# Branch projections as rounded halves and remainders in fp32r, in a hybrid recurrent decoder step

## What was changed

The branch tiles join the split stream: ScalarE and VectorE prepare them like the others, and TensorE runs 24 fp32r products for one where it ran eight fp32 products. The mixer's output is split too, in two pieces of two blocks each: ScalarE writes the rounded half over the mixer's gate blocks, which nothing reads any more, and VectorE writes the remainder in place of the output. A semaphore of its own counts each half, and `o_final` now counts blocks (four to a mixer). VectorE's final product of a mixer becomes two instructions of two blocks (the fourth mixer's four stay four). GpSimd clears `xt` ahead of two copies rather than after them, and one semaphore goes.

```diff
-SPLIT = [t for t, x in enumerate(PLAIN) if x[0] not in ("br", "pproj")]
+SPLIT = [t for t, x in enumerate(PLAIN) if x[0] != "pproj"]
...
+            split_set = [branch_split[:, 12 * ZW * q:12 * ZW * (q + 1)].rearrange("p (b w) -> p b w", w=ZW) for q in range(2)]
...
+        def o_high(n, k):
+            return split_set[n % 2][:, GATE0[n] + k, 0:TOK]
+        def o_low(n, k):
+            return split_set[n % 2][:, OUT0[n] + k, 0:TOK]
...
-                if kind == "br":
-                    pe.wait_ge(o_final, 4 * L + n + 1)
-                w = weights(x) if kind in ("br", "pproj") else None
+                w = weights(x) if kind == "pproj" else None
...
                 elif kind == "br":
+                    high, low = split_weights(t)
+                    m = 4 * L + n
                     for o in range(2):
                         bank_is_free(t, o)
                         for k in range(4):
-                            src = zblk(n, OUT0[n] + k)[:, 0:TOK]
-                            last = mm(bank(o)[:, 0:TOK], w[4 * o + k], src, start=k == 0, stop=k == 3)
+                            if b == 0 and o == 0 and k % 2 == 0:
+                                pe.wait_ge(o_high_ready, 4 * m + k + 2)
+                            mm(bank(o)[:, 0:TOK], high[4 * o + k], o_high(n, k), start=k == 0, stop=False)
+                            mm(bank(o)[:, 0:TOK], low[4 * o + k], o_high(n, k), start=False, stop=False)
+                        for k in range(4):
+                            if b == 0 and o == 0 and k % 2 == 0:
+                                pe.wait_ge(o_low_ready, 4 * m + k + 2)
+                            last = mm(bank(o)[:, 0:TOK], high[4 * o + k], o_low(n, k), start=False, stop=k == 3)
...
             def out_norm(L, n, slot):    # ScalarE
...
+                for k in range(0, 4, 2):
+                    act.wait_ge(o_final, 4 * m + k + 2)
+                    A(split_set[n % 2][:, GATE0[n] + k:GATE0[n] + k + 2, 0:TOK], zset[n % 2][:, OUT0[n] + k:OUT0[n] + k + 2, 0:TOK],
+                      ACT.Copy).then_inc(o_high_ready, 2)
                 if slot + 1 < NSLOT[n]:
                     fill(L, n, slot + 1)
...
                         last = stt(o4[:, b, :], o4[:, b, :], PVc("ssd_norm", b), rs4[:, b // 2, :], ALU.mult, ALU.mult)
+                        if b % 2:
+                            last.then_inc(o_final, 2)
                 else:
-                    last = tt(o4, g4, rs4, ALU.mult)
-                last.then_inc(o_final, 1)
-                dve.wait_ge(o_final, m + 1)
+                    for b in range(0, 4, 2):
+                        tt(o4[:, b:b + 2, :], g4[:, b:b + 2, :], rs4[:, b:b + 2, :], ALU.mult).then_inc(o_final, 2)
+                for k in range(0, 4, 2):
+                    dve.wait_ge(o_high_ready, 4 * m + k + 2)
+                    tt(split_set[n % 2][:, OUT0[n] + k:OUT0[n] + k + 2, 0:TOK], o4[:, k:k + 2, :],
+                       split_set[n % 2][:, GATE0[n] + k:GATE0[n] + k + 2, 0:TOK].bitcast(F32), ALU.subtract).then_inc(o_low_ready, 2)
                 fill(L, n, slot + 1)
...
-                dve.wait_ge(xt_zero, L + 1)
...
+                G.memset(xt, 0.0)
                 G.tensor_copy(xm, i8)
                 G.tensor_copy(xth, i8).then_inc(inv_ready, 2)
-                G.memset(xt, 0.0).then_inc(xt_zero, 1)
```

More of the change, by code:

```diff
@@ L324, in build @@
         ffn_low_ready = semaphore("ffn_low_ready")
+        o_high_ready = semaphore("o_high_ready")
+        o_low_ready = semaphore("o_low_ready")
         params_in = [semaphore(f"params{L}_in") for L in range(DEPTH)]
@@ L370, in build @@
         abs_ready = semaphore("abs_ready")
-        xt_zero = semaphore("xt_zero")
         inv_ready = semaphore("inv_ready")
@@ L477, in build @@
             ffn_high, ffn_low = [flat(x).rearrange("p (f t) -> p f t", f=NF) for x in (ffn_high_t, ffn_low_t)]
+        with (nc.sbuf_tensor("before_branches", [P, (RING + 2 * MIX_SLOTS) * TILE + 3 * KD * TOK + NMIX], F32),
+              nc.sbuf_tensor("branch_split", [P, 24 * ZW], F32R) as branch_split):
+            split_set = [branch_split[:, 12 * ZW * q:12 * ZW * (q + 1)].rearrange("p (b w) -> p b w", w=ZW) for q in range(2)]
         at = [0]
@@ L1411, in _ @@
                 gla(L)
-                pe.wait_ge(o_final, 4 * L + 1)
+                pe.wait_ge(o_final, 4 * (4 * L + 1))
                 pe.wait_ge(stream_act, taken_before(T_OF[("z", L, 1, 11)] + 1, "act"))
@@ L1416, in _ @@
                 ssd(L)
-                pe.wait_ge(o_final, 4 * L + 4)
                 for b in range(4):
@@ L1537, in gate @@
                 if 4 * L + n > 0:
-                    act.wait_ge(o_final, 4 * L + n)
+                    act.wait_ge(o_final, 4 * (4 * L + n))
                 A(gate_of(n), zset[n % 2][:, GATE0[n]:GATE0[n] + 4, 0:TOK], ACT.Tanh).then_inc(gate_tanh, 1)
```

## What the kernel has to compute

```python
z = u @ prm['w_in'][i]
...
oa = (rmsnorm(oa, prm['gla_norm'][i]) * jax.nn.silu(heads(gg, GLA_H))).reshape(B_, L, -1)
...
br = jnp.stack([oa, ob, oc, od], axis=2)
proj = jnp.einsum('blnv,nvd->blnd', br, prm['w_branch'][i])
gates = jax.nn.sigmoid(mg.reshape(B_, L, N_BRANCH, D_MODEL))
out = jnp.sum(gates * proj, axis=2) @ prm['w_out'][i]
```

## The kernel as it stood

| | |
|---|---|
| time, median of 3 runs (lowest to highest) | 2492.32 us (2487.5 to 2495.61) |
| the profiled execution: its time, its span | 2491.76 us, 2489.5 us |
| TensorE busy | 2302.9 us, 93% of the span |
| VectorE busy | 1567.9 us, 63% |
| ScalarE busy | 1103.6 us, 44% |
| GpSimd busy | 172.0 us, 7% |
| mean granted TensorE clock | 0.939 |
| from 190 to 600 us (first layer's mixers): TensorE, VectorE, ScalarE busy | 382.71, 208.56, 121.08 us of 410 |
| from 1060 to 1490 us (second layer's mixers): the same | 402.63, 218.09, 133.54 us of 430 |

### Its profile

The page is one execution under the profiler, slowest core; times in us unless marked ns, Lnnn a source line. Parts: engine busy times, 40 slices in busy tenths (PEclk is TensorE's granted clock), DMA queues, the critical chain, the costliest instruction groups (busy, mean ns, idle before and its releaser), DMA issues.

```text
span 2489.5 us, 36291 instructions
## 1 busy us (share of the span) xinstructions
PE 2302.9 (93%) x14458; PEld 2000.9 (80%) x14458; DVE 1567.9 (63%) x1902; ACT 1103.6 (44%) x1310; POOL 172.0 (7%) x229
## 2 busy tenths in 40 slices
PE   7989999899999888899999797999999999999986
PEld 6878979777999788789888677787887878778765
DVE  4444663545554454455643644889889898898965
ACT  3332432223443343234322231766666666666733
POOL 0120211201000001111111110000000000000000
PEclk8989999779999999899997897899999999999988
DMA  4323422124344332333320321989889898898941
GB/s 182 108 97 136 160 100 76 64 69 138 132 167 163 131 130 96 104 129 127 121 103 26 116 89 49 370 329 332 324 306 346 327 336 328 299 350 322 342 152 71
DMA packets 163734, 457.39 MB, mean 184 GB/s; under 512 B 9864, under 2 KB 10410, under 8 KB 161010
## 3 DMA queue, kind: packets, MB, share of 16 engines
q1 hardware_dynamic: 159938, 432.14, 48.5%
q0 software_dynamic: 3632, 22.95, 2.6%
HBM read 444.05 MB, written 11.00 MB: 183 GB/s over the span
## 4 chain that ended last, share of the span: by engine, by line
PE 39%; DVE 8%; issue 3%; ACT 1%; DMA 0%; DVEq 0%; SPq 0%; POOL 0%; ACTq 0%; POOLq 0%
PE ps L1334 4%; PE ps L1336 4%; PE ps L1335 4%; DVE weights_low L2390 4%; PE ps L1355 3%; PE ps L1353 3%; PE ps L1354 3%; PE ps L777 2%; PE ps L810 2%; PE ps L779 2%; PE ps L778 2%; PE ps L1319 1%; PE ps L935 1%; PE ps L1302 1%; PE ps L1131 1%
## 5 line engine op out<-in xcount | busy, mean ns | idle before, releaser
L2390 DVE TENSOR_TENSOR weights_low<-expert_raw,weights_high 128x2048 fp32r<-128x2048 f32 x264 | 604.0, 2290 | 74.5 <-PE ps L1355 49.5
L1708 ACT ACTIVATE weights_high<-expert_raw 128x2048 fp32r<-128x2048 f32 x264 | 506.6, 1919 | 259.7 <-PE ps L1336 165.1
L777 PE MATMUL ps<-u_high,mix_high 128*128 128x288 f32 x1800 | 558.9, 310 | 14.0 <-DVE mix_low L1828 13.0
L778 PE MATMUL ps<-u_low,mix_high 128*128 128x288 f32 x1800 | 545.0, 303 | 0.0
L779 PE MATMUL ps<-u_high,mix_low 128*128 128x288 f32 x1800 | 542.6, 301 | 0.0
L1828 DVE TENSOR_TENSOR mix_low<-ring,mix_high 128x1024 fp32r<-128x1024 f32 x254 | 319.7, 1263 | 287.6 <-ACT mix_high L1444 271.0
L777 PEld LDWEIGHTS ps<-u_high,mix_high 128*128 128x128 f32 x1800 | 351.8, 195 | 27.8 <-issue 19.0
L778 PEld LDWEIGHTS ps<-u_low,mix_high 128*128 128x128 f32 x1800 | 352.3, 196 | 0.7
L779 PEld LDWEIGHTS ps<-u_high,mix_low 128*128 128x128 f32 x1800 | 352.3, 196 | 0.0
L1444 ACT ACTIVATE mix_high<-ring 128x1024 fp32r<-128x1024 f32 x254 | 266.7, 1052 | 147.9 <-PE ps L779 56.2
L1334 PE MATMUL ps<-weights_high,gathered_high 128*128 128x512 f32 x704 | 279.4, 397 | 3.4 <-DVE gathered_low L2402 3.4
(11 more groups left out here) (405 smaller groups left out, 2988.6 us busy)
## 6 DMA issues: line engine op xcount, KB each, us to landing
expert_raw<-in_stream SPq DMA_DIRECT2D x264, 1024.0 KB, 5.5
ring<-in_stream SPq DMA_DIRECT2D x290, 512.0 KB, 3.3
mixer_memory<-in_state POOLq DMA_DIRECT2D x8, 1024.0 KB, 5.9
state_s<-mixer_memory POOLq DMA_DIRECT2D x8, 1024.0 KB, 5.0
mixer_memory<-in_const POOLq DMA_DIRECT2D x2, 1240.0 KB, 5.9
h<-in_x SPq DMA_DIRECT2D x1, 1152.0 KB, 5.2
y<-arena POOLq DMA_DIRECT2D x1, 1152.0 KB, 4.4
state_p<-mixer_memory POOLq DMA_DIRECT2D x8, 128.0 KB, 5.2
```

The source lines that it names most:

```text
L777: mm(out, high[k], u_high[:, k, :], start=k == 0, stop=False)
L778: mm(out, high[k], u_low[:, k, :], start=False, stop=False)
L1708: A(w_high[:, n % HIGHS], raw[n % RAWS], ACT.Copy).then_inc(w_high_ready, 1)
L2390: tt(w_low[:, n % LOWS], raw[n % RAWS], w_high[:, n % HIGHS].bitcast(F32), ALU.subtract).then_inc(w_low_ready, 1)
```

## A guess before measuring

TensorE was taken to set the pace in the two mixer stages. Its 22 us gain, less 3, 6, 2 and 1 us, left 10 to 12 us saved: 2481 us forecast, range 2467 to 2497 us.

## Timing with the edit

Slower: a run takes 0.55% more time than it did.

The kernel got slower: 2507.1 us (median of 5 runs, 2506.45 to 2514.5) against 2495.61 us for the kernel before on the same chip (5 runs, 2487.5 to 2499.61). The ratio is 1.0055, with a 95% interval from 1.0038 to 1.0071. The profiled execution took 2506.45 us, its span is 2504.4 us, and its mean granted TensorE clock 0.933.

What follows compares the result with a forecast made beforehand.

Steps and rivals of the forecast that it cites:

- A branch tile gets 0.69 us cheaper on TensorE: In the mixer stages, a branch tile would fall from 3.96 us to near 3.27 us of TensorE time.
- 22 us of TensorE time in all: Over all 32 branch tiles, the split form would save TensorE 22 us, of which not all arrives.
- VectorE gets 32 remainders (40 us) and output halves (about 18 us, 2 to 2.5 in the chain of each mixer): VectorE's added work: a 1263 ns remainder per branch tile, and 2 to 2.5 us per mixer in its serial chain.
- For most of VectorE's new work TensorE has other tiles to run: At the mixers' outputs, TensorE's other tiles would cover most of VectorE's longer chain; remaining delays 1 or 2 us.
- the sum: Saving over both layers: 22 us less 3, 6, 2 and 1 for tiles and waits, leaving 10 to 12 us.
- The late VectorE at the third mixer's branch tiles gets later by 3 us per layer: At TensorE's 8.8 us wait for a bank, new remainders would delay VectorE by 3 us per layer.
- the first mixer's tiles gain nearly in full and the fourth's all but 1 us per layer: No loss was set against the first mixer's branch tiles; short waits at the fourth's first ones may take 1 us per layer.
- The strongest way to the other side: Through most of the mixers VectorE's chain sets the pace, TensorE's gain goes into waiting, and the time is about 2500 us.

## Afterwards

### Why the prediction was wrong

I forecast 2481 us, 10 to 12 us faster; it came 11.5 us slower. **The main cause: VectorE runs in order, and six remainders per layer (1.14 us each in the chain), with the stands before them and the output's two halves, were put in front of the convolutions and bank emptyings that TensorE waits for.** In the first layer that lengthened the third mixer's start by 6.4 us (46.79 to 53.20) and the passage from the third to the fourth mixer by 5.8 (52.85 to 58.68). Of the 6.4 us, 3.0 are the same matmuls at a lower granted clock; in the second layer, where the kernel before had that lower clock as well, the start grew by 3.4 us (49.77 to 53.21). With the remainders of all sixteen branch tiles of a layer cut to a sixteenth of their columns, and everything else kept, these two stretches shrank by 3.35 and 3.06 us and the kernel took 2497.32 us, 0.03% over the kernel before (interval -0.1% to +0.16%).

The clock has a part in the 11.5 us, but it is not the main cause. The runs of the new kernel have mean clocks of 0.931 to 0.933, 21 runs of the kernel before 0.931 to 0.941 with a median of 0.937; the one of these at 0.933 took 2501.39 us, where the new kernel took 2506.45 to 2509.46 at 0.933. With the remainders cut short the clock was no higher (0.927 to 0.933), and the loss was gone all the same.

Point by point:

- *A branch tile gets 0.69 us cheaper on TensorE.* Right in size. Where nothing is waited for, and at a clock of 1.00, VectorE's remainders, one per branch tile, start 3.88 us apart before (496.79 and 500.67) and 3.16 us after (508.25 and 511.41). A page of the Trainium skill, "FP8 and Floating Point Precision", section "TensorE Precision Notes", says that a true fp32 product takes four passes through the array. The trace agrees roughly with three passes against four (0.75): 3.16 over 3.88 is 0.81.
- *22 us of TensorE time in all.* Busy time fell by 11.8 us only (2302.9 to 2291.1). The two profiled executions have granted clocks of 0.939 and 0.933, so the form's own share cannot be read from that difference.
- *VectorE gets 32 remainders (40 us) and output halves (about 18 us, 2 to 2.5 in the chain of each mixer).* Near: the remainders came to 40.9 us more, the halves to 13.2, and in the third mixer's chain the halves cost 1.8.
- *For most of VectorE's new work TensorE has other tiles to run; delays after the outputs of the other mixers cost 1 or 2 us more.* **This is the step that failed.** It was read from the end of the fourth mixer, where VectorE was done 4.6 us before TensorE came to the branch tiles (1468.8 and 1473.44), and carried over to mixers where VectorE's chain is tight. The third mixer's start was not in the sum at all. There the kernel before had two remainders ahead of the last convolution pair; the change put two more there, one behind a stand of 2.75 us, and a third behind the pair, ahead of the bank emptying. Cost: 9.8 us over both layers as measured (6.4 and 3.4), about 7 at a like clock. The second mixer's start was not in the sum either: one remainder ahead of a pass that TensorE needs made it wait 2.23 us in each layer, 4.5 us in all.
- *The late VectorE at the third mixer's branch tiles gets later by 3 us per layer.* Right mechanism, mis-sized: the wait of 8.8 us became 14.1, and the stretch grew by 5.8 us per layer, 1.8 for the output's halves and 3.9 for three remainders with a stand of 0.47.
- *By the sum, the first mixer's tiles gain nearly in full and the fourth's all but 1 us per layer.* The wait at the fourth mixer's first tiles was 0.93 us per layer, as forecast. Yet with only the first and fourth mixer's tiles split, the kernel took 2494.36 us, 0.9995 of the kernel before (0.9982 to 1.0009): these 16 tiles, worth 11 us by the sum, brought no gain clear of the scatter. The waits of 2.23 and 0.93 us account for 6.3 us of it, and what of the rest went with the lower clock of these runs (0.931 to 0.934) is not shown. With only the other two split it was 1.0042 (1.0026 to 1.0058).
- *The strongest way to the other side*, VectorE's chain setting the pace, was what happened, at certain places and not through most of the mixers; its time, about 2500 us, was 7 us short.

Putting the last convolution pair of the third mixer ahead of the new remainders took 3.45 us out of that stretch in both layers, but the total, 2508.56 us, did not fall. That order is the cause there is shown in the stretch; that the time could be had back by order alone is not.

### What to carry to other kernels

When work moves from the busiest engine to two that look half idle, write down for each stretch the order of the receiving engine, and find the items behind which the busy engine waits: a new item ahead of them is paid for at any share of busy time (here three remainders of 1.14 us, a stand of 0.47 and 1.8 us of output halves made 5.7 of 5.8 us, with VectorE 63% busy). A preparation that must wait for the consumer's slot can cost more than its duration, since it holds back all that stands behind it (stands of 1.23 to 2.75 us here before a remainder of 1.23). A wait that is already there (8.8 us here) says that its chain has no slack: price every addition to that chain at once. And compare the same matmuls in both traces before a stretch's growth is put down to a wait: 3.0 of 6.4 us were clock here.

### What the runs showed of the hardware

The same code took two durations at two granted clocks. From the third mixer's last solve to the last wait before the end of its core (435.52 us in the first layer) the kernel before needs 17.67 us in the first layer and 22.42 in the second. This is the view by windows of the kernel before; columns: us, busy time and instructions of TensorE, its weight loads, VectorE, ScalarE and GpSimd, then granted clock, DMA share, GB/s.

```profile
417.85:435.52 17.67, 15.86 (x121) 15.41 (x121) 6.31 (x9) 2.66 (x4) 0.00 (x0) 0.90 0.18 60
1306.96:1329.38 22.42, 20.62 (x120) 20.16 (x120) 6.31 (x9) 2.66 (x4) 0.00 (x0) 0.70 0.14 48
```

VectorE and ScalarE have the same busy time to a hundredth; TensorE's clock was granted at 0.90 in one and 0.70 in the other, a mixture of its two levels, 2.4 and 1.2 GHz. Just ahead of both stretches TensorE ran the same small solve products, for 47.11 us in the first layer and 45.58 in the second. Over 21 runs the kernel before took from 2486.96 us, at a mean clock of 0.941, to 2502.11 us, at 0.931. A difference of a few us between two single profiles can therefore be clock alone; the passage from the third to the fourth mixer, with 52.85 and 52.91 us before and 58.68 in both layers after, ran at like clocks in all four cases (0.73 and 0.74 before, 0.71 after).
